# Start of a hybrid decoder step: loads of x and W_in in another order and in other pieces, per-tile waits, the first projection between the transpositions

**Profile.** How to read it: one execution, slowest core, us unless ns; L and a number is a source line. 1 busy time by engine, 2 the same in 40 slices (tenths; PEclk the granted TensorE clock), 3 DMA queues, 4 the chain that set the end, 5 groups by cost and what they waited for, 6 DMA issues and landing times.

```text
span 2330.1 us, 37270 instructions
## 1 busy us (share of the span) xinstructions
PE 2098.0 (90%) x12814; PEld 1720.7 (74%) x12816; DVE 1562.8 (67%) x3186; ACT 896.3 (38%) x1455; POOL 1035.0 (44%) x968
## 2 busy tenths in 40 slices
PE   5988877987788699699999959999999999999997
PEld 3534443444645499699999958888888888888886
DVE  1333782675123377888899825888888888888775
ACT  2114553121422322355555534333444333333333
POOL 1001023442100122077687437777777777753211
PEclk9998778998887799899999989999999999999999
DMA  5000012555730341488898875799999999999973
GB/s 203 9 9 21 1 31 77 162 170 183 250 118 1 129 145 37 159 233 224 224 241 233 249 271 179 257 352 354 354 337 329 332 331 333 331 336 336 312 269 118
DMA packets 241126, 479.92 MB, mean 206 GB/s; under 512 B 49361, under 2 KB 141906, under 8 KB 239698
## 3 DMA queue, kind: packets, MB, share of 16 engines
q1 hardware_dynamic: 162674, 314.60, 40.0%
q0 software_dynamic: 71680, 144.69, 19.4%
q10 hardware_dynamic: 6624, 18.88, 2.3%
HBM read 436.26 MB, written 41.80 MB: 205 GB/s over the span
## 4 chain that ended last, share of the span: by engine, by line
PE 52%; DVE 4%; DMA 2%; ACT 1%; issue 0%; POOL 0%; SPq 0%; POOLq 0%; ACTq 0%
PE psC L2298 30%; PE psC L2315 20%; DMA rU<-in_peer_uT 2%; DVE Ul L2124 2%; PE psC L2286 1%; DVE gi L1474 1%; ACT Uh L2044 1%; DVE ohC L2140 0%; DVE gv L1471 0%; DMA gates<-gst 0%; DVE ohI L2137 0%; DVE cand L1478 0%; DVE wide L1555 0%; SPq L1932 0%; POOL stD L2031 0%
## 5 line engine op out<-in xcount | busy, mean ns | idle before, releaser
L2298 PE MATMUL psC<-xh,Uh 128*128 128x256 f32 (+1 forms) x2048 | 611.2, 298 | 45.0 <-DVE Ul L2124 43.1
L2298 PE MATMUL psC<-xl,Uh 128*128 128x256 f32 (+1 forms) x2048 | 605.7, 296 | 0.0
L2298 PE MATMUL psC<-xh,Ul 128*128 128x256 f32 (+1 forms) x2048 | 605.2, 296 | 0.0
L2298 PEld LDWEIGHTS psC<-xh,Uh 128*128 128x128 f32 x2048 | 387.2, 189 | 58.0 <-issue 25.6
L1993 POOL DMA_INDIRECT ring<-in_peer_v,idxV x256 | 299.3, 1169 | 248.6 <-DVE h L2181 142.1
L2298 PEld LDWEIGHTS psC<-xh,Ul 128*128 128x128 f32 x2048 | 387.7, 189 | 5.8
L2298 PEld LDWEIGHTS psC<-xl,Uh 128*128 128x128 f32 x2048 | 387.1, 189 | 0.0
L2124 DVE TENSOR_TENSOR Ul<-rU,Uh 128x1024 fp32r<-128x1024 f32 x256 | 312.1, 1221 | 90.9 <-ACT Uh L2044 89.7
L2001 POOL DMA_INDIRECT aS<-acts,idxA x256 | 301.7, 1179 | 79.6 <-issue 77.7
L2181 DVE SCALAR_TENSOR_TENSOR h<-ring,wS,h 128x1024 f32<-128x1024 f32 x256 | 327.7, 1287 | 7.7 <-DMA ring<-in_peer_v,idxV 7.4
L2044 ACT ACTIVATE Uh<-rU 128x1024 fp32r<-128x1024 f32 x256 | 269.9, 1054 | 112.5 <-DMA rU<-in_peer_uT 109.5
(11 more groups left out here) (307 smaller groups left out, 3040.6 us busy)
## 6 DMA issues: line engine op xcount, KB each, us to landing
rU<-in_peer_uT SPq DMA_DIRECT2D x256, 512.0 KB
rV<-in_peer_v SPq DMA_DIRECT2D x128, 512.0 KB, 5.2
gr<-gates SPq DMA_DIRECT2D x32, 640.0 KB, 7.5
arena<-in_poolM SPq DMA_DIRECT2D x128, 128.0 KB, 2.1
acts<-stage SPq DMA_DIRECT2D x32, 512.0 KB, 5.4
gates<-gst ACTq DMA_DIRECT2D x6, 2048.0 KB, 9.0
wraw<-in_w_pq SPq DMA_DIRECT2D x16, 512.0 KB, 3.9
gates<-zeros SPq DMA_DIRECT2D x4, 2048.0 KB, 9.1
```

What stands on the lines that cost most here:

```text
L2298: last = M(bank(6 + k, hi - lo), a[:, at, c], x[:, d, lo:hi], start=(d == 0 and a is Uh and x is xh), stop=(d == KD - 1 and x is xl))
```

**Starting point.**

| | before |
|---|---|
| time, median of 3 | 2332.36 us (2329.33 to 2332.99) |
| the profiled execution's own time | 2331.77 us |
| its span | 2330.1 us |
| mean granted clock of TensorE | 0.939 |
| TensorE matmul busy | 2098.0 us (90%) |
| VectorE busy | 1562.8 us (67%) |
| ScalarE busy | 896.3 us (38%) |
| GpSimd busy | 1035.0 us (44%) |
| read and written in HBM | 436.26 MB, 41.80 MB |

**Computes.**

```python
D_MODEL = 1024; SEQ = 512; DEC_BATCH = 8; DEC_SEQ = 8      # 512 prompt tokens, 64 sample tokens
IN_WIDTH = 1768                                            # columns of the combined input projection

def rms_norm(x, g):
    y = x * lax.rsqrt(jnp.mean(x * x, axis=-1, keepdims=True) + NORM_EPS)
    return y * g

def mixer_inputs(xn, pos, w_in, mla_q_norm, w_uq, mla_kv_norm, w_uk):
    cq, ckv, kr, dq, dk, dv, iq, iw, ik = jnp.split(xn @ w_in, offs, axis=-1)
    q = (rms_norm(cq, mla_q_norm) @ w_uq).reshape(b, t, MLA_HEADS, MLA_NOPE + MLA_ROPE)
    ckv = rms_norm(ckv, mla_kv_norm)
    kr, dq, dk, iq, ik = (rope(a, pos) for a in (kr, dq, dk, iq, ik))
    ...

def reference(x_prompt, x_sample, ...):
    for h in (h_p, h_s):                       # prompt, then sample
        xn = rms_norm(h, norm_mix)
        q_lat, q_r, ckv, kr, dq, kv, iq, iw, ik = mixer_inputs(xn, pos, w_in, ...)
        o_lat = mla_attend(q_lat, q_r, pos, ckv, kr)
        o_dsa = dsa_attend(dq, iq, iw, pos, ik, topk, fetch_kv)
        h = h + mixer_output(o_lat, o_dsa, w_uv, w_o)
        h = h + cross_attend(rms_norm(h, norm_mem), mk, mv, wq_x, wo_x)
        h = h + peer(rms_norm(h, norm_ffn), w_pq, peer_keys, peer_u, peer_v)
    # outputs: rms_norm(h, norm_final) and the new cache rows
```

**Change tried.** The loads of x are issued first, each tile with a semaphore of its own; the identity (the first 256 columns of the constants) and the gains go after the first tile. W_in comes as four pieces of 442 columns, each with a semaphore, the rest of the constants after the first piece, and the gain of the latent norm last. ScalarE squares a tile as soon as it has landed, into a region of its own for each tile, and waits for the transposition only before it scales. TensorE transposes tiles 0 and 1, projects tile 0, piece by piece as W_in lands, then transposes tiles 2 to 4 and goes on with the projection of tile 1. VectorE makes its bfloat16 constants after the gains instead of before.

```diff
+        squares = region(22984, NBLK, D)
...
+        x_in = [sem(f"x_in{t}") for t in range(NBLK)]
+        win_in = [sem(f"win_in{c}") for c in range(4)]
...
         @block.sync
         def _(sp):
-            sp.dma_start(cst[:], T["cst"]).then_inc(S["cst_in"], 16)
             for t in range(4):
-                sp.dma_start(h[:, t, :], T["x_prompt"][0, t * P:(t + 1) * P, :]).then_inc(S["x_in"], 16)
-            sp.dma_start(h[0:NS, 4, :], T["x_sample"].rearrange("b t d -> (b t) d")).then_inc(S["x_in"], 16)
-            sp.dma_start(gcol[:], T["gcol"]).then_inc(S["gk_in"], 16)
-            sp.dma_start(gkv[:], T["mla_kv_norm"].broadcast_to([P, P])).then_inc(S["gk_in"], 16)
-            for k in range(KD):
-                sp.dma_start(win[:, k, :], T["w_in"][:, k, :]).then_inc(S["win_in"], 16)
+                sp.dma_start(h[:, t, :], T["x_prompt"][0, t * P:(t + 1) * P, :]).then_inc(x_in[t], 16)
+                if t == 0:
+                    sp.dma_start(cst[:, 0:C_CAUSAL], T["cst"][:, 0:C_CAUSAL]).then_inc(S["id_in"], 16)
+                    sp.dma_start(gcol[:], T["gcol"]).then_inc(S["gk_in"], 16)
+            sp.dma_start(h[0:NS, 4, :], T["x_sample"].rearrange("b t d -> (b t) d")).then_inc(x_in[4], 16)
+            for c in range(4):
+                w = slice(c * PC, (c + 1) * PC)
+                sp.dma_start(win[:, :, w], T["w_in"][:, :, w]).then_inc(win_in[c], 16)
+                if c == 0:
+                    sp.dma_start(cst[:, C_CAUSAL:], T["cst"][:, C_CAUSAL:]).then_inc(S["cst_in"], 16)
+            sp.dma_start(gkv[:], T["mla_kv_norm"].broadcast_to([P, P])).then_inc(S["gkv_in"], 16)
...
                 def square(t):
                     u, R = base + t, nrows(stage, t)
                     if stage == "mix":
-                        act.wait_ge(S["x_in"], 16 * NBLK)
-                    elif stage == "mem":
+                        act.wait_ge(x_in[t], 16)
+                        nc.scalar.activation(squares[0:R, t, :], src_of(stage, t), ACT.Square,
+                                             accum_out=st[0:R, u:u + 1]).then_inc(S["sq_done"], 1)
+                        return
+                    if stage == "mem":
...
                     act.wait_ge(S["rstd_done"], u + 1)
+                    if stage == "mix" and u >= 2:
+                        act.wait_ge(S["tp_done"], 2 * (u - 1))
                     nc.scalar.activation(xs_of(stage)[0:R, u % 2, :], src_of(stage, t), ACT.Copy,
                                          scale=st[0:R, 80 + u:81 + u]).then_inc(S["xs_done"], 1)
...
         @block.vector
-            dve.wait_ge(S["cst_in"], 16)
-            V.tensor_copy(id16[:], ident).then_inc(S["c16"], 1)
-            V.tensor_copy(causal16[:], causal).then_inc(S["c16"], 1)
-            for a in range(2):
-                last = V.tensor_scalar(same16[64 * a:64 * a + 64].rearrange("p b c -> p (b c)"), same, NEG, None, ALU.mult)
-            last.then_inc(S["c16"], 1)
...
-            dve.wait_ge(S["gk_in"], 32)
+            dve.wait_ge(S["gk_in"], 16)
             norm_gain("mix")
+            dve.wait_ge(S["id_in"], 16)
+            dve.wait_ge(S["cst_in"], 16)
+            dve.wait_ge(S["gkv_in"], 16)
+            (the four lines of id16, causal16 and same16, as they were)
...
         @block.tensor
-            def norm_transpose(stage):
+            def norm_transpose(stage, lo=0, hi=NBLK):
                 base, n, _ = NORM[stage]
-                for t in range(n):
+                for t in range(lo, min(n, hi)):
...
-            pe.wait_ge(S["cst_in"], 16)
-            norm_transpose("mix")
-
-            pe.wait_ge(S["win_in"], 16 * KD)
+            pe.wait_ge(S["id_in"], 16)
 
             def project(t):
                 R = rows(t)
                 pe.wait_ge(S["xT_done"], 2 * (t + 1))
                 for c in range(4):
+                    if t == 0:
+                        pe.wait_ge(win_in[c], 16)
                     if t >= 1:
                         pe.wait_ge(S["pj_act"] if c < 2 else S["pj_dve"], 2 * (t - 1) + c % 2 + 1)
...
+            norm_transpose("mix", 0, 2)
             for t in range(NBLK + 1):
+                if t == 1:
+                    norm_transpose("mix", 2)
                 if t < NBLK:
                     project(t)
                 if t >= 1:
                     transposes(t - 1)
```

More of the change, by code:

```diff
@@ L188, in block_a @@
         sinT = cst[:, C_SIN:C_SIN + 320].rearrange("p (t c) -> p t c", t=NBLK)
-        names = """cst_in x_in win_in wsm_in pt_in mem_in late_in wox_in wo_in wh_in gk_in
+        names = """cst_in id_in gkv_in wsm_in pt_in mem_in late_in wox_in wo_in wh_in gk_in
             sq_done ms_done rstd_done xs_done tp_done xT_done pj_mm pj_act pj_dve
@@ L635, in norm_gain @@
                             .then_inc(S["xT_done"], 1)
-            dve.wait_ge(S["gk_in"], 32)
+            dve.wait_ge(S["gk_in"], 16)
             norm_gain("mix")
+            dve.wait_ge(S["id_in"], 16)
+            dve.wait_ge(S["cst_in"], 16)
+            dve.wait_ge(S["gkv_in"], 16)
+            V.tensor_copy(id16[:], ident).then_inc(S["c16"], 1)
+            V.tensor_copy(causal16[:], causal).then_inc(S["c16"], 1)
+            for a in range(2):
+                last = V.tensor_scalar(same16[64 * a:64 * a + 64].rearrange("p b c -> p (b c)"), same, NEG, None, ALU.mult)
+            last.then_inc(S["c16"], 1)
             chain = [0]
```

**Outcome.** The kernel now needs 0.51% less time.

| | before | after |
|---|---|---|
| time, median of 5 | 2332.36 us (2328.25 to 2333.49) | 2318.35 us (2313.01 to 2321.5) |
| ratio | | 0.9949, 95% interval 0.9936 to 0.9961 |
| the profiled execution's own time | 2331.77 us | 2313.01 us |
| its span | 2330.1 us | 2311.3 us |
| mean granted clock of TensorE | 0.939 | 0.943 |

The kernel is 0.5% faster: 14.0 us between the medians, 9 to 15 us by the interval of the ratio. The two spans differ by 18.8 us; the profiled execution of after is the fastest of its five.

What follows compares the result with a forecast made beforehand. The prediction took the serial preamble, with TensorE idle until 32.64 us, as the bound. Starting projection 16.6 us earlier, less about 4 us for transpositions, nets about 12.7 us: 2319.5 us, range 2314 to 2328.

Steps and rivals of the forecast that it cites:

- The start of the first projection: On TensorE, once the first piece of W_in lands: near 16 us instead of 32.64, 16.6 us earlier.
- The cost between the projections: Three transpositions between the first and second projection on TensorE, at 0.69 us per half's gain: about 4 us.
- The rope that starts later on VectorE: Rope about 6 us later after each late transposition, inside the next projection's 24 us: nothing added.
- The net: Whole start of the kernel: about 12.7 us earlier, giving 2319.5 us.
- That the gain reaches the end: All later stages wait for this starting chain, so the net 12.7 us should reach the end.
- The narrower rows: Loads of W_in: 1,768-byte rows at half rate, last piece near 46 us, gain 3 or 4 us, time 2329; no separate chance.
- The clock: Later TensorE-paced stretches: two further 58 us slices fall from 0.9 to 0.7, costing some 23 us, time 2342; no separate chance.

Runs made afterwards that it cites:

- the kernel with row pieces: The change, but with W_in loaded in eight row pieces, all awaited before the first projection: 2333.62 us, ratio 1.0016 to the kernel before.
- late start: The change, but with ScalarE's first square held until the last small weight has landed: 2346.99 us, ratio 1.0069 to the kernel before.

**Why the prediction was right, and where its terms were off.**

**The cause.** The first projection had two things to wait for, and both ended at nearly the same time: the serial preamble of squares, scalings and transpositions at 32.6 us, and W_in, loaded by rows, at about 30.8 us. Only the change of both moves it. With column pieces of W_in alone the kernel took 2332.21 us (ratio 1.0006, 0.9996 to 1.0016); with the early x and the squares in their own places alone, 2329.39 us (0.9995, 0.9985 to 1.0005). With both, and TensorE's order as before, it took 2316.57 us (0.9942, 0.9925 to 0.9958). The transposition of the fifth projected tile, the point at which TensorE has done with the start, stood at 174.30 us before, at 175.17 and 174.02 with one part, at 158.77 with both, and at 163.06 with the whole change. The Trainium skill, "Perfetto Trace Analysis", DMA Optimizations, says that splitting DMAs into smaller chunks may allow some to start sooner. The traces agree only for a split by columns. The pieces became fewer and larger, four instead of eight, and the direction is what counts: a column piece is enough for a part of the projection, and it was there at 17.96 us, while a row piece is not, and the last one came at some 31. The preamble was shortened in two ways. The first tile is scaled at 9.19 us instead of 15.09. And with the squares in regions of their own, ScalarE scales a tile every 2.1 us instead of every 4.3, since it no longer waits for a transposition before it squares. No run separates these two. With all five tiles transposed first, the last transposition ended at 19.20 us, 13.5 earlier than before; 5.9 of these are there at the first scaling, so some 7.6 are the shorter step, an estimate.

**The start of the first projection.** The prediction gave 16 us, and it was 17.96. It had all of x landed by 11 us, and it was about 13.3 us (the sample tile was issued at 3.7 us and took 9.6). The second tile's square waited for its transfer until 8.13 us, so two tiles were transposed by 14.4 us and not by 12.5. The first tile, put at 4.5 us, was there at 4.46. The first piece of W_in then came as the last thing awaited, as said. This is the term that was mis-sized, by 2 us. The waits for single tiles of x are a small part of it: with the first square held until all of x was there, 9.9 us later, the fifth tile's transpositions came only 2.06 us later.

**The cost between the projections.** Forecast about 4 us, measured 3.87 us (43.28 to 47.15 us). The rope that starts later on VectorE cost nothing: TensorE's wait ahead of the fifth tile's transpositions is 8.71 us before and after.

**The net.** Forecast 12.7 us earlier, measured 11.24 us at the fifth tile's transpositions and 14.0 us between the medians. The difference of these two is within the scatter: over seven kernels with 4 to 10 timed executions each, the median time less the time of that transposition is 2155.3 to 2158.2 us. So that 2318.35 us came within 1.2 us of the forecast 2319.5 is partly luck: the start was 2 us later than forecast, and the median fell 2.8 us further than the start explains. Against the medians of the kernel before in its 13 and 19 later executions, 2330.35 and 2330.69 us, the gain is 12.0 and 12.3 us. Two small slips in the forecast changed nothing: 12.7 us off 2332.36 give 2319.7 us, and 128 matmuls in 49.76 us are 0.78 us a product, 0.74 only behind the slow start.

**That the gain reaches the end.** It does. With the first square held back, the fifth tile's transpositions came 25.75 us later and the time rose by 28.64 us, to 2346.99 us; so a shift of the start reaches the end in full.

**The order of TensorE.** The prediction took the three transpositions between the projections as the price of an earlier start and did not ask what the start would be without it. That step was missing. With all five tiles transposed first, the projection started at 19.13 us instead of 17.96, and the fifth tile's transpositions stood 4.29 us earlier than with the change. The new order is a loss at this place: it buys 1.17 us and pays 3.87 us for the transpositions and 1.6 us for a slow start of the projection behind the gap. With all five first, the first projection took 23.87 us, 2.0 less than in the kernel before, so a part of the 15.5 us at the fifth tile is this slow start that went away. In the time the 4 us are not shown: 2316.57 against 2318.35 us, with executions that lie 5 and 8 us apart in the two kernels.

**The narrower rows.** The rival that rows of 1,768 bytes move at half the rate did not come true. Here is the rate of all transfers in slices of 1.5 us over the first 60 us, with the change:

```profile
GB/s 0 158 350 257 363 401 166 296 255 382 402 404 386 384 377 384 384 381 378 382 379 393 393 201 31 0 0 0 0 0 11 0 0 0 0 0 0 0 55 109
```

It stands at 377 to 404 GB/s while the pieces of W_in move; before, it was 398 to 429 GB/s. That is about 10% less, and the loads end some 3 us later. With the column pieces alone the rate was much the same, 380 to 398 GB/s, and the loads ended only some 1.5 us later, so the rows are not all of the 3 us. The Trainium skill, "Perfetto Trace Analysis", DMA Optimizations, says that transfers below 2 KB carry significant overhead each; with rows of 1,768 bytes against 7,072 the traces agree in direction, and the size here is 10%. TensorE waited only for the first piece, so the lower rate cost at most some 0.4 us, an estimate from that piece's 1.8 MB at the two rates.

**The clock.** The rival that the clock would fall by two further slices in later stretches did not come true either. Here is the granted clock in 40 slices with the change, in tenths; three slices stand at 7, and before it was four:

```profile
PEclk9989888988887799999999979999999999999999
```

But the clock is what makes single executions mislead. In the two profiled executions the spans differ by 18.8 us. Of that, 7.6 us come from the 48 matmuls of the indexer's scores and what stands just ahead of them, which the change does not touch: 840 ns a matmul before, 534 ns after. The granted clock from 200 to 245 us was 0.73 before and 0.89 after. The profiled execution after was the fastest of five, and that of the kernel with all tiles transposed first, which showed 535 ns too, the fastest of four; the other six traces show 830 to 847 ns. The other four executions of the change had mean clocks of 0.937 to 0.939, as the kernel before has, and the kernel before had one of 2319.82 us at 0.946 too. So such executions occur with and without the change; whether it makes them more frequent is not shown. Whoever reads the pair of traces alone credits the change with a third too much.

What stays open: the total of the kernel that waits for all of x, which has one timed execution, 2329.06 us. Its trace puts 7.6 us more than the change's into the 48 matmuls of the indexer's scores, at a low clock, and 5.7 us into a later stretch with longer waits for paged loads, neither of which its edit touches; why they fell so in that execution is not shown.

**What to carry to other kernels.**

Before a wait is shortened, read from the trace when the others at the same place end: here the transfer's issue and its time to landing gave 30.8 us against 32.6 us, so either part alone could bring about 1.8 us at most, and both together brought 15.5 at the milestone behind them. When work is reordered to start the bottleneck engine earlier, price the old order under the new conditions too: with x early, all five transpositions were done 1.2 us after the first piece of weights was there. Judge changes of a few us at a milestone close behind them, and take the total only from many executions.

**What the runs showed of the hardware.**

How fast the first projection starts depends on what TensorE did ahead of it, and an idle gap there costs more than its length. The columns are the stretch, its length, the busy times of TensorE, weight load, VectorE, ScalarE and GpSimd, the granted clock, and the DMA share and rate. First the change (an idle time of 3.58 us before 17.96):

```profile
18.00:20.00 2.00, 2.00 (x3) 1.11 (x4) 0.00 (x0) 0.00 (x0) 0.00 (x0) 0.50 1.04 386
20.00:22.00 2.00, 2.00 (x5) 0.91 (x4) 0.00 (x0) 0.00 (x0) 0.00 (x0) 0.75 1.05 380
22.00:24.00 2.00, 2.00 (x7) 0.95 (x6) 0.00 (x0) 0.00 (x0) 0.00 (x0) 1.00 1.05 383
```

and the kernel with row pieces (an idle time of 18.02 us before 31.37):

```profile
32.00:34.00 2.00, 2.00 (x4) 0.96 (x3) 0.00 (x0) 0.00 (x0) 0.00 (x0) 0.50 0.68 252
34.00:36.00 2.00, 2.00 (x4) 0.80 (x4) 0.00 (x0) 0.00 (x0) 0.00 (x0) 0.50 0.00 1
36.00:38.00 2.00, 2.00 (x6) 0.99 (x5) 0.00 (x0) 0.00 (x0) 0.00 (x0) 0.73 0.00 0
```

The granted clock stands at 0.50, the level of 1.2 GHz, when the matmuls begin, and at 1.00 some us later, in the second kernel from 38 us on. The Trainium skill, "TensorE: Matmul & The Clock Gate", What's actually happening, says that the throttled state is the default and activity releases it; in these two traces the clock agrees, from the gap on.

The first projection takes 25.48 us and 26.80 us here, against 23.9 us in the three kernels where transpositions lead up to it with pauses of at most some 0.5 us: all tiles transposed first, all of x awaited, late start. But a gap right ahead of it is not needed for a slow start. In the kernel before, the projection follows the last transposition at once, yet takes 25.9 us, and with column pieces alone 26.6. There the transpositions of the tiles stand 2.34 us apart, and TensorE is busy for 9.1 of the 16.6 us ahead. The granted clock does not show it, the weight loads do. They belong to identical matmuls, and are 0.74 us apart until 36.5 us and 0.37 us from then on:

```profile
34.00:36.00 2.00, 2.00 (x4) 0.93 (x3) 0.00 (x0) 0.00 (x0) 0.00 (x0) 1.00 0.00 0
...
35.75 0.34 PEld L1007 LDWEIGHTS psA<-arena,xT 128*128 128x128 f32 x1 [0.40 <-issue]
36.49 0.32 PEld L1007 LDWEIGHTS psA<-arena,xT 128*128 128x128 f32 x1 [0.40 <-issue]
36.99 0.19 PEld L1007 LDWEIGHTS psA<-arena,xT 128*128 128x128 f32 x1 [0.18 <-issue]
```

Transfers with many short rows held the queue that issues them. Here is SyncE's queue, the eight row pieces of W_in before, then the last three column pieces and the load behind them with the change:

```profile
5.46 4.20 SPq L327 DMA_DIRECT2D arena<-in_w_in  x8
...
7.80 12.68 SPq L331 DMA_DIRECT2D arena<-in_w_in  x3
20.52 3.60 SPq L334 DMA_DIRECT2D gkv<-in_mla_kv_norm  x1
```

Before, the loads behind W_in were issued from 9.7 us on. With the change nothing waited for them. With all tiles transposed first VectorE waited 14.7 us for the gain of the latent norm (`gkv`), and TensorE still ran its first two projections without a pause.
